# Dense matmuls of 640 tokens: column parts of 320 and 320, or of 384 and 256

**Profiler page.** How to read it: one execution, slowest core, us unless ns; L and a number is a source line. 1 busy time by engine, 2 the same in 40 slices (tenths; PEclk the granted TensorE clock), 3 DMA queues, 4 the chain that set the end, 5 groups by cost and what they waited for, 6 DMA issues and landing times. The chain is left out here.

```text
span 3128.5 us, 43457 instructions
## 1 busy us (share of the span) xinstructions
PE 2851.9 (91%) x18052; PEld 2667.2 (85%) x18052; DVE 1490.7 (48%) x1863; ACT 943.2 (30%) x1240; POOL 476.5 (15%) x325
## 2 busy tenths in 40 slices
PE   8999997996778899999989999979957787999997
PEld 7999997895546799999989999968945477999997
DVE  5333336477764453333363324365776635442333
ACT  4221223245134233122332212233452333321222
POOL 2000002047230300000120000120671313000001
PEclk9999998998789899999999999989976898999998
DMA  4222212112011021221212121222121011212111
GB/s 153 71 71 85 69 59 77 63 68 65 16 61 54 28 95 61 74 81 65 83 54 77 61 91 62 72 71 81 35 65 76 1 68 39 84 57 91 67 61 67
DMA packets 51694, 209.59 MB, mean 67 GB/s; under 512 B 14048, under 2 KB 14432, under 8 KB 35712
## 3 DMA queue, kind: packets, MB, share of 16 engines
q1 hardware_dynamic: 50544, 205.36, 19.5%
q10 hardware_dynamic: 1040, 2.69, 0.2%
HBM read 197.85 MB, written 10.19 MB: 66 GB/s over the span
## 5 line engine op out<-in xcount | busy, mean ns | idle before, releaser
L274 PE MATMUL ps<-hr,wr 128*128 128x320 f32 x11424 | 1728.0, 313 | 90.8 <-DVE hr L390 55.1
L274 PEld LDWEIGHTS ps<-hr,wr 128*128 128x128 f32 x11424 | 1698.5, 190 | 113.2 <-issue 55.2
L274 PE MATMUL ps<-hid,wr 128*128 128x320 f32 x4224 | 620.8, 309 | 0.0
L274 PEld LDWEIGHTS ps<-hid,wr 128*128 128x128 f32 x4224 | 619.9, 188 | 0.0
L269 DVE TENSOR_TENSOR wr<-stage,wr 128x2048 fp32r<-128x2048 f32 x164 | 377.2, 2300 | 221.9 <-ACT wr L265 221.9
L265 ACT ACTIVATE wr<-stage 128x2048 fp32r<-128x2048 f32 x164 | 312.2, 1903 | 340.7 <-DVE arena L579 267.2
L562 DVE TENSOR_TENSOR arena<-ps,arena 128x640 f32<-128x640 f32 x88 | 72.5, 824 | 546.7 <-PE ps L274 545.1
L536 POOL TENSOR_TENSOR arena<-arena 128x640 f32<-128x640 f32 x28 | 44.3, 1583 | 1736.9 <-ACT arena L514 1736.9
L505 ACT ACTIVATE arena<-arena 128x640 f32<-128x640 f32 x88 | 65.1, 740 | 803.0 <-DVE arena L562 803.0
L728 POOL TENSOR_TENSOR proj<-proj,arena 128x640 f32<-128x640 f32 x120 | 206.5, 1721 | 102.7 <-ACT arena L720 88.8
L1183 PE MATMUL ps<-proj 128*128 128x256 f32 x264 | 87.4, 505 | 69.8 <-issue 44.8
(11 more groups left out here) (208 smaller groups left out, 2191.3 us busy)
## 6 DMA issues: line engine op xcount, KB each, us to landing
stage<-in_wgu SPq DMA_DIRECT2D x88, 1024.0 KB, 4.8
stage<-in_wd SPq DMA_DIRECT2D x32, 768.0 KB, 4.2
stage<-in_w_in SPq DMA_DIRECT2D x24, 1024.0 KB, 4.9
stage<-in_wd SPq DMA_DIRECT2D x32, 640.0 KB, 3.9
stage<-in_w_out SPq DMA_DIRECT2D x8, 1024.0 KB, 5.2
arena<-in_ic SPq DMA_DIRECT2D x16, 256.0 KB, 2.7
hf<-bias_table SPq DMA_DIRECT2D x2, 2048.0 KB, 10.4
arena<-in_kc SPq DMA_DIRECT2D x16, 256.0 KB, 5.9
```

What stands on the lines that cost most here:

```text
L274: mm = pe.matmul(out, w(s), v(t), start=start and n == 0, stop=stop and n == 2)
```

**Timings so far.**

- time, median of 2 runs: 3130.67 us (3129.92 and 3131.42)
- span of the profiled execution, first to last instruction: 3128.5 us
- PE (matmul) busy: 2851.9 us, 91%, 18,052 instructions
- PEld (weight load) busy: 2667.2 us, 85%
- DVE (VectorE) busy: 1490.7 us, 48%
- ACT (ScalarE) busy: 943.2 us, 30%
- POOL (GpSimd) busy: 476.5 us, 15%
- line 274, matmuls of 320 columns: 2348.8 us of the PE's 2851.9
- mean granted TensorE clock: 0.944 of full speed

**Computes.**

```python
def half_ffn(x, norms, w_gu, w_down):
    h = rms_norm(x, norms[0])
    g, u = jnp.split(h @ w_gu, 2, axis=-1)                 # 1024 -> 2 * 2816
    return x + 0.5 * rms_norm((jax.nn.silu(g) * u) @ w_down, norms[1])

def trunk_layer(x, ...):
    x = half_ffn(x, ...)                                   # FFN 1
    m, st = token_mixer(rms_norm(x, norm_mix[0]), ...)     # h @ w_in; attention, recurrence, conv; @ w_out
    x = x + rms_norm(m, norm_mix[1])
    return half_ffn(x, ...), st                            # FFN 2
```

**Change tried.** The 640 tokens are taken as 384 and 256 columns. The first part fills columns 128 to 511 of its bank and the second columns 0 to 255 of the next, so that both lie end to end. VectorE then reads the 640 as one run in place of two runs of 320. The number of matmuls and loads, their order, and the waits are the same.

```diff
--- before.py
+++ after.py
@@ -28,6 +28,8 @@
 SEQ, NS, LS, PAST = 512, 8, 16, 512
 TOK = SEQ + NS * LS
 HALF = TOK // 2
+WIDE = 3 * 128
+FIRST = 512 - WIDE
 KD = D // 128
 KF = DFF // 128
 KA_F, KB_F = 12, KF - 12
@@ -150,6 +152,14 @@
 
         def flat(view):
             return view.rearrange("p a n -> p (a n)")
+
+        def parts_of(bank):
+
+            return ((ps[:, bank, FIRST:512], slice(0, WIDE)), (ps[:, bank + 1, 0:TOK - WIDE], slice(WIDE, TOK)))
+
+        def run_of(bank):
+
+            return flat(ps[:, bank:bank + 2])[:, FIRST:FIRST + TOK]
 
         def halves(view):
 
@@ -277,9 +287,8 @@
         def product_tile(pe, j, k, c, width, size, v, start, stop):
 
             at_ = k * size + 128 * c
-            for a in range(2):
-                mm = three(pe, ps[:, 4 * j + 2 * c + a, 0:HALF], lambda s: wr[:, j, s, at_:at_ + 128],
-                           lambda t: v[:, t, k, a * HALF:(a + 1) * HALF], start, stop)
+            for bank, cols in parts_of(4 * j + 2 * c):
+                mm = three(pe, bank, lambda s: wr[:, j, s, at_:at_ + 128], lambda t: v[:, t, k, cols], start, stop)
             return mm
 
         def pair_of_tiles(pe, i, j, n0, width=2, split=None, split0=0):
@@ -552,16 +561,15 @@
                         split_lo(dve, 0, 0, 0)
                     lead.dve_part(dve)
                     lead.dve_norm(dve)
-                    rs2 = halves(rs)
                     dve.sem_inc(hid_ready, 1)
                     for f0, nf, gu, dn in chunks:
                         with dve.Fori(0, nf // 2) as i:
                             for j in range(2):
                                 dve.wait_ge(used, i * 2 + (gu + j + 1))
                                 dve.wait_ge(hid_ready, i * 2 + (R + f0 + j + 1))
-                                dve.tensor_tensor(halves(sg[:, 0]), ps[:, 4 * j:4 * j + 2, 0:HALF], rs2,
+                                dve.tensor_tensor(sg[:, 0], run_of(4 * j), rs,
                                                   ALU.mult).then_inc(g_scaled, 1)
-                                dve.tensor_tensor(halves(sg[:, 1]), ps[:, 4 * j + 2:4 * j + 4, 0:HALF], rs2,
+                                dve.tensor_tensor(sg[:, 1], run_of(4 * j + 2), rs,
                                                   ALU.mult).then_inc(evac, 1)
                                 if opening and f0 == 0 and j:
                                     dve.wait_ge(table_out, 16)
@@ -574,11 +582,11 @@
                                 split_lo(dve, i, j, gu + 2)
                         def down_tile(i, j, split):
                             dve.wait_ge(used, i * 2 + (dn + j + 1))
-                            src = ps[:, 4 * j:4 * j + 2, 0:HALF]
+                            src = run_of(4 * j)
                             if f0 == 0:
-                                dve.tensor_copy(halves(yv[:, i, j, :]), src).then_inc(evac, 1)
+                                dve.tensor_copy(yv[:, i, j, :], src).then_inc(evac, 1)
                             else:
-                                dve.tensor_tensor(halves(yv[:, i, j, :]), halves(yv[:, i, j, :]), src,
+                                dve.tensor_tensor(yv[:, i, j, :], yv[:, i, j, :], src,
                                                   ALU.add).then_inc(evac, 1)
                             if split:
                                 split_lo(dve, i, j, dn + 2)
@@ -650,7 +658,7 @@
                         dve.wait_ge(used, OUTP + s + 1)
                         j = s % 2
                         for c in range(2):
-                            cp = dve.tensor_copy(halves(y[:, 2 * s + c]), ps[:, 4 * j + 2 * c:4 * j + 2 * c + 2, 0:HALF])
+                            cp = dve.tensor_copy(y[:, 2 * s + c], run_of(4 * j + 2 * c))
                         cp.then_inc(evac, 1)
                         if s < 3:
                             split_lo(dve, s // 2, s % 2, OUTP + 2)
@@ -898,10 +906,10 @@
 
                     def part(q, k):
                         n, c, _ = BLOCKS[q]
-                        for a in range(2):
-                            at_ = k * 256 + 128 * c
-                            mm = three(pe, ps[:, 2 * (q % 2) + a, 0:HALF], lambda s: wr[:, n % 2, s, at_:at_ + 128],
-                                       lambda t: hr[:, t, k, a * HALF:(a + 1) * HALF], k == 0, k == KD - 1)
+                        at_ = k * 256 + 128 * c
+                        for bank, cols in parts_of(2 * (q % 2)):
+                            mm = three(pe, bank, lambda s: wr[:, n % 2, s, at_:at_ + 128], lambda t: hr[:, t, k, cols],
+                                       k == 0, k == KD - 1)
                         return mm
 
                     lead.pe_start(pe)
@@ -1040,7 +1048,7 @@
                             dve.wait_ge(logits, NIDX)
                         if slot in (QA, QA + 1, QA + 2):
                             dve.wait_ge(mixed, NS)
-                        dve.tensor_tensor(halves(proj[:, slot]), ps[:, 2 * (q % 2):2 * (q % 2) + 2, 0:HALF], halves(rs),
+                        dve.tensor_tensor(proj[:, slot], run_of(2 * (q % 2)), rs,
                                           ALU.mult).then_inc(p_evac, 1)
                         if q == 3:
                             dve.wait_ge(wi_mm, 2)
```

**Forecast.** The prediction took TensorE alone to bound the dense products: 7,824 wide and 7,824 narrow matmuls cancel, their 2349 us stay 2349 us, and the rest of the span isn't touched, giving 3134 us, range 3118 to 3215.

**After the run.** Slower: a run takes 0.76% more time than it did.

With the change the kernel takes 3154.35 us (median of 2 runs, 3153.49 to 3155.21) against 3130.67 us: a ratio of 1.0076, 95% interval 1.0059 to 1.0093, or 23.7 us more. That is inside 2%, and clear of noise. The profiled execution after has a span of 3153.4 us (3155.21 us as timed), 24.9 us over the span before.

What follows compares the result with a forecast made beforehand.

Steps and rivals of the forecast that it cites:

- The verdict of no change: Whole kernel: the same time was likeliest, chance 0.68, against 0.28 for slower and 0.04 for faster.
- Where the limit is: Dense products: TensorE alone is the limit, with 684 matmuls per 100 us at the full granted clock, 146.2 ns each.
- VectorE's single run buys nothing: PSUM evacuation: one run of 640, even if shorter than 824 ns, buys next to nothing; VectorE waits 545 us for tiles.
- A fixed part plus a part per column: Dense matmuls: wide ones lose what narrow ones gain, a pair stays at 292.4 ns and the line at 2349 us.
- A floor under the narrow matmul: Narrow dense matmuls: a longer weight load could limit their step; expected not to bite, or 5 ns each, 39 us.
- the price of the load: Weight load of an f32 matmul: 117 ns, if the 234 ns step of one-column matmuls is two loads.
- The room that the range left upward: Whole kernel: the range reached 3215 us, above the likeliest 3134 us.
- No way to gain, since the step is never concave in the columns: Dense matmuls: a step never concave in the columns leaves no way to gain 2%; chance of faster 0.04.

**Why the prediction was right in its verdict and short in its sum.**

**The main cause.** TensorE's step depends on the widths of the neighbouring matmuls. A row of three matmuls of 384 columns and three of 256, over and over, takes 887 to 893 ns per six where six of 320 take 880. Over 2,608 sixes that is some 21 of the 23.7 us. Nothing else in the change costs: with equal widths in the new layout, read in the new way, the kernel took 3130.0 us, a ratio of 0.9999 to the kernel before. And nothing but the row does: cut at another place in the block, the same row took 3152.1 us, while the same matmuls took 3127.1 us with wide and narrow in turn (one execution), and 3121.9 us with every second block of six reversed, so that the widths come in runs of six. The verdict of no change came out right because this price is 0.8% and stays under 2%, and not because the stream kept its step.

**Where the limit is: right.** The forecast said that TensorE alone bounds the dense products. It does after the change too: it is busy for all of 100 us at the full granted clock, and does 674 to 679 matmuls there instead of 684.

**VectorE's single run buys nothing: right.** The evacuation takes 824 ns before and after, and its engine waits 556 us for TensorE's tiles.

**A fixed part plus a part per column: right for a run of one width, wrong as a sum of this kernel.** This is the step that failed. The forecast said that every wide matmul loses exactly what its narrow partner gains, so that a pair stays at 292.4 ns (a count over windows of 100 us, which takes in matmuls cut by the ends; from start to start it is 293.3). With all wide matmuls of a tile ahead of all its narrow ones, deep in these long runs, that is so: 173.3 and 120.0 ns, 293.3 together, where two of 320 columns take 293.3. But a step isn't a function of its own width alone. In three FFNs of the change the first wide matmul after a narrow one has a step of 182.5 ns, 9.2 over the steady 173.3, the two behind it 170.8 and 175.0, and the narrow ones 117.5, 120.8 and 120.0: 8.3 ns over steady on the wide ones, 1.7 under on the narrow ones. In the third FFN the wide ones are 3.3 ns over and the narrow ones 10.0. In runs of six the wide ones sum to 4.5 ns over steady, and the narrow ones to 10.8 ns under. In the long runs the first six narrow steps after wide ones are the same as in runs of six to 0.1 ns, the seventh is 117.6 ns, and from the eighth on they are 120.0. So a narrow run gives back time in its first seven steps; runs of three give back little of it, or none, and still pay for the wide ones.

**A floor under the narrow matmul: it doesn't bite, but the price of the load was right by luck.** The forecast put the narrow step at 119 ns and feared a weight load of 117 ns under it, worth up to 39 us at 5 ns each. The steady narrow step measures 120.0 ns, and single ones in a narrow run 116.7, so no floor shows there. The 117 ns were half of 234, the busy time of 120 one-column matmuls divided by their count. But that busy time was the sum of two groups that take turns and overlap, and part of them ran at the lower clock:

```profile
500.65 0.36 PE L320 MATMUL ps<-ones,arena 128*128 128x1 f32 x2
500.87 0.36 PE L319 MATMUL ps<-ones,arena 128*128 128x1 f32 x2
...
2050.22 0.56 PE L319 MATMUL ps<-ones,arena 128*128 128x1 f32 x2
2050.64 0.56 PE L320 MATMUL ps<-ones,arena 128*128 128x1 f32 x2
```

From start to start two of them take 0.22 us at the full clock and 0.42 us at half, so one, with its own load, steps by some 112 ns at the full clock. A load of this f32 form costs at most that, without any halving. The Trainium skill, page "TensorE: Matmul & The Clock Gate", section "LDWEIGHTS (loading the stationary operand)", gives P / 1.2 ns, 107 ns for the 128 columns of a load. The steps of 112 and 116.7 ns agree with it as upper bounds; the records of the loads last about 188 ns and overlap, so no run shows a load's price by itself. The room that the range left upward was meant for this floor. That the 23.7 us fell into it is luck, since the runs ruled the floor out.

**No way to gain, since the step is never concave in the columns: wrong as an argument.** The same matmuls in runs of six run 0.24% faster than the kernel before. That is far from 2%, so the chance was not badly placed, but the reasoning had again taken a step to depend on its own columns only.

**The point forecast,** 3134 us, was 20 us low; the range of 3118 to 3215 us held the time.

What stays open is what inside TensorE makes the steps depend on the neighbours. The traces show the starts of matmuls and loads and nothing below them, and the price isn't one per passage from one width to the other: passages at every matmul cost nothing (880.0 ns per six), at every third 7 to 13 ns per six, and at every sixth they give 6 ns per twelve.

**What to carry to other kernels.**

When a change redistributes work among instructions of one engine and the totals stay, look for what depends on the row of instructions as well as for floors: a step that is exactly linear in a uniform stream need not be so in a mixed one. Uneven parts can't win by their widths here, and the order is worth from -0.2% to +0.8%, so it has to be measured before a split is judged. A reordering that groups the parts over a whole tile also moves the waits at the tile's start: with all wide matmuls of a tile before all narrow ones the stream regained the loss, and the four openings, 24 us longer, gave it away again, in three of them with the granted clock down from about 0.9 to 0.6. And busy times of groups that take turns on a pipelined engine must not be added: a price per instruction is read from start to start.

**What the runs showed of the hardware.**

- At the full granted clock (the 2.4 GHz level) a uniform stream of float32r matmuls, each with its own 128x128 load, steps by 120.0, 146.67 and 173.33 ns for 256, 320 and 384 columns. That is one column per cycle plus 13.3 ns, 32 cycles.
- In stretches where the granted clock is 0.50 (the 1.2 GHz level), the steps are 213.3, 266.7 and 320.0 ns for the same widths: one column per cycle and nothing beside it. In the kernel before these are, among others, the matmuls from 511.25 us on, behind one-column matmuls and a wait of 5.7 us, and those from 541.94 us on, behind a wait of 5.9 us. At this clock the row of widths costs nothing either: three of 384 and three of 256 columns take 1600 ns with the change, as six of 320 do before. The Trainium skill, page "TensorE: Matmul & The Clock Gate", section "Back-to-back issue gap", gives N / 1.2 ns for the cold clock, and these steps agree. For the warm clock it gives N / 2.4 + 2.5 ns for the isolated gap, 135.8 ns at 320 columns, and says that the loads count in a stream with them; the trace has 146.7 ns, and the measurement decides.
- The row of widths has more than one steady pattern. In three FFNs the change's six steps run at 887 ns in the median and in the third FFN at 893, where they are 170.8, 175.0, 177.5, 127.5, 117.5 and 125.0 ns in the mean; this FFN lost 6.8 us and the others 3.4 each. Which pattern a stretch falls into isn't explained by these runs.
- Two matmul outputs lying end to end across two PSUM banks are read by VectorE in one run of 640 in 824 ns, the time of two runs of 320 in two banks.
